# The 64-row level of a 128x128 triangular inverse: two 64 by 64 corner products, or the same products over the whole array

## The chip, the cores and the metric

The kernel runs on one core of a Trainium2 chip. The metric is the device time of one execution in microseconds. Engines are named as the profile names them: PE (TensorE matmuls), PEld (its weight loads), DVE (VectorE), ACT (ScalarE), POOL (GpSimd) and SP (the queue that issues most DMAs).

## The reference, cut to what matters

One hybrid layer: a combined input projection of the normalised input, a differential-attention branch, a gated delta-rule branch, and a gated merge. The change lies in the delta rule. Per chunk of 64 tokens and per head it solves a unit lower triangular system:

```
a_strict = where(tri_strict, (k_beta @ k^T) * gamma, 0)          # 64 x 64 per chunk and head
sol      = triangular_solve(a_strict + eye, rhs, lower=True)
v_new    = u - w @ state;   o = q_dec @ state + a_intra @ v_new
state    = state * g_last + k_tail^T @ v_new
```

The kernel takes the rows in tiles of 128 tokens (`NT` = 8 tiles, 4 heads each), so that it inverts a 128x128 triangular matrix per tile and head, as one step of the recurrence.

## The kernel before, in words

**Stages.** Projection tiles (three matmul passes of 128x512 each over a high and a low part of the weights, lines 1139, 1141, 1143), convolution, then the delta stage, from about 228 to 515 us of the span, then attention by heads, the two up-projections and the output projection. In the delta stage, PE works through 17 further projection tiles as "fill": `fill_to(place)` puts so many fill matmuls between two steps of the recurrence, and the numbers in `B_AT` say how many. A step that is ready before its place costs PE its own time only. ACT and POOL follow the same places with `keep_up(place)`: for each fill tile, ACT rounds the weights (`w_hi`, line 745) and POOL makes the rest (`w_lo`, line 607, in `split_lo`), and PE can start a half tile only when its `w_lo` is there.

**The inverse.** DVE multiplies the products of keys by the decays to `U` (line 1752), inverts the 16x16 diagonal blocks by columns (`column`, lines 1783 and 1785), and spreads them into `V` (line 1792). PE then doubles the block size three times:

- the 16-row level, over the whole array: `first_X` transposes `V` (line 1299), ACT stores `X` (905), `level_Y` multiplies `X` by `um`, a masked copy of `U` made on POOL (`level_mask`, line 667; PE line 1306), ACT stores `Y` (911), `level_X` multiplies by `V` (1312), DVE updates `X` (`update_X`, 1823), `level_V` transposes back (1317);
- the 32-row level by 32 by 32 corners (`corners_Y` 1326, `corners_V` 1336 and 1340), which read `U` itself; DVE's `corner_X` (1828) fills `X`;
- the 64-row level by 64 by 64 corners: `corner_Y` (1347) reads `U[0:64, h, 64:128]` as the stationary operand, `take_Y` (911) stores 64 rows, `corner_V` (1353) multiplies them with `V`, `take_corner` (931) stores the corner.

A group of four float32 products appears in the trace as eight loads and eight matmuls.

**What stands around it.** On POOL the order per tile is `carry` (`Sg`, 674), `level_mask` (`um`, 667), `out_pow` (`o_r`, 679), with `split_lo` between them where its place comes. On DVE, after `V` come `carried`, `out_mean`, `norm_out` (`o_f`, line 1816, from POOL's `o_r`; then `on_b`, 1818), `update_X`, `write_y`, `corner_X`, `differences` (`gam`, 1711) and `weights`. ACT does `decay` (888, on `gam`) just before the last `take_Y` of a tile. PE's `out_transpose` (1294) stands behind `level_V`.

Of the kernel before, what the change touches and what calls it, by code (L numbers as in the profile page):

```python
# [37 lines left out]
ACT = mybir.ActivationFunctionType  # L38
AX = mybir.AxisListType

P = 128
SEQ, DM = 1024, 1024
NT = SEQ // P
NK = DM // P
HALF = 512
CHUNK = 64
SUB32 = 32
HEADS = 4
# [10 lines left out]
BLK = 16  # L59
N_BLK = P // BLK  # L60
LEVELS = 3
# [14 lines left out]
def hybrid_block(nc, x, norm_w, w_in, da_q_gain, da_k_gain, da_lambda, da_out_gain, conv_w,  # L76
                 gdn_a_log, gdn_dt_bias, gdn_norm_w, w_up_da, w_up_gdn, w_out, out):
    ctx = ExitStack()
    with ctx:
        def sig(name, per=1, lead=0):  # L80
            return Signal(ctx.enter_context(nc.semaphore(name)), per, lead)

        def sb(scope, name, shape, dt=F32):
            return scope.enter_context(nc.sbuf_tensor(name, shape, dt))
# [33 lines left out]
        PS = ctx.enter_context(nc.psum_tensor("PS", [P, 8, HALF], F32))  # L118


        scope = ExitStack()
# [9 lines left out]
        scope_ab = ExitStack()  # L131
        conv_out = sb(scope_ab, "conv_out", [P, 12, SEQ])
        S = sb(scope_ab, "S", [P, HEADS, P])
        masks = sb(scope_ab, "masks", [P, P])
        mask_neg = sb(scope_ab, "mask_neg", [P, P])
        unit = sb(scope_ab, "unit", [P, BLK])
        neg_unit = sb(scope_ab, "neg_unit", [P, 1])
# [2 lines left out]
        scope = ExitStack()  # L140
# [13 lines left out]
        scope = ExitStack()  # L154
# [9 lines left out]
        U = sb(scope, "U", [P, HEADS, P])  # L164
        um = sb(scope, "um", [P, HEADS, P])
        V = sb(scope, "V", [P, HEADS, P])
        X = sb(scope, "X", [P, HEADS, P])
        Y = sb(scope, "Y", [P, HEADS * CHUNK])
        Sg = sb(scope, "Sg", [P, HEADS, P])
        on_b = sb(scope, "on_b", [P, HEADS, P])  # L170
        u_quad = sb(scope, "u_quad", [P, HEADS, 2 * BLK])
# [18 lines left out]
        scope = ExitStack()  # L190
# [24 lines left out]
        scope = ExitStack()  # L215
# [6 lines left out]
        scope = ExitStack()  # L222
# [50 lines left out]
        st_sum = sig("st_sum", 2, lead=4)  # L273
# [17 lines left out]
        u_ready = sig("u_ready")  # L291
# [4 lines left out]
        outer_ready = sig("outer_ready", BLK - 2)  # L296
        v_diag_ready = sig("v_diag_ready", BLK)
        v0_ready = sig("v0_ready")
        um_ready = sig("um_ready")
        x0_T = sig("x0_T")  # L300
        x0_ready = sig("x0_ready")
        y_mm = sig("y_mm", LEVELS)
        y_ready = sig("y_ready", LEVELS)
        x_mm = sig("x_mm", LEVELS - 1)
        x_ready = sig("x_ready", LEVELS - 1)
        v_mm = sig("v_mm", LEVELS)
# [87 lines left out]
        def b_place(t, what):  # L394

            if t < 0:
                return 0 if what == "products" else B_AT[what] + B_FIRST - B_STEPS
            if t == NT - 1 and what == "out":
                return B_FIRST + t * B_STEPS + B_AT["X"]
            return B_FIRST + t * B_STEPS + B_AT[what]  # L400
# [63 lines left out]
        def halves(tile, level, which):  # L464

            return tile.rearrange("p h n -> p (h n)").rearrange("p (b two s) -> p b two s", two=2, s=1 << level)[:, :, which, :]
# [112 lines left out]
        def _(pool):  # L579
            made = [0]  # L580

            def link(ins):

                made[0] += 1
                ins.then_inc(consts_ready.sem, 1)
                pool.wait_ge(consts_ready.sem, made[0])
# [18 lines left out]
            def split_lo(pair, b):  # L605
                pool.wait_ge(w_hi_ready.sem, w_hi_ready.at(pair * 2 + b))
                pool.tensor_tensor(w_lo[:, b, :], w_raw[:, b, :], w_hi[:, b, :].bitcast(F32), ALU.subtract)\  # L607
                    .then_inc(w_lo_ready.sem, 1)
# [11 lines left out]
                        split_lo(0, b)  # L620


            link(pool.memset(masks[:, :], 0.0))
            for n in range(2):
                split_lo(n + 1, 0)
                split_lo(n + 1, 1)
                if n > 0:
                    continue
                s = BLK

                second = masks[:, :].rearrange("p (b two s) -> p b two s", two=2, s=s)[:, :, 1, :]
                nb = P // (2 * s)
                link(pool.memset(second, 1.0))
                link(pool.affine_select(out=second, in_=second, compare_op=ALU.is_ge, fill=0.0,
                                        base=0, pattern=[[-2 * s, nb], [0, s]], channel_multiplier=1))
                link(pool.affine_select(out=second, in_=second, compare_op=ALU.is_ge, fill=0.0,
                                        base=s - 1, pattern=[[2 * s, nb], [0, s]], channel_multiplier=-1))
# [17 lines left out]
            def keep_up(place):  # L655

                while events and events[0][0] <= place:
                    _, what, g, b = events.pop(0)
                    if what == "split":
                        split_lo(G_FILL + 1 + g, b)  # L660

            def level_mask(t):

                pool.wait_ge(u_ready.sem, u_ready.at(t))
                if t > 0:
                    pool.wait_ge(y_mm.sem, y_mm.at(t - 1, 1))
                pool.tensor_tensor(um[:, :, :], U[:, :, :], masks[:, :].unsqueeze(1).broadcast_to([P, HEADS, P]),
                                   ALU.mult).then_inc(um_ready.sem, 1)

            def carry(t):  # L670

                pool.wait_ge(eg_ready.sem, eg_ready.at(t))
                pool.wait_ge(s_ready.sem, s_ready.at(t - 1))
                pool.tensor_tensor(Sg[:, :, :], S[:, :, :], egl[:, t % 2, :].unsqueeze(2).broadcast_to([P, HEADS, P]), ALU.mult)\
                    .then_inc(sg_ready.sem, 1)

            def out_pow(t):
                pool.wait_ge(o_ms_ready.sem, o_ms_ready.at(t))
                pool.tensor_tensor(o_r[:, :], o_ms[:, :], neg_half[:, 0:HEADS], ALU.pow).then_inc(o_pow.sem, 1)

            pool.wait_ge(units_ready.sem, N_UNITS)
            for t in range(-1, NT):
                if t > 0:
                    keep_up(b_place(t, "state"))
                    carry(t)
                if t + 1 < NT:
                    keep_up(b_place(t, "products") + 8)
                    level_mask(t + 1)
                if t >= 0:
                    keep_up(b_place(t, "X") + 2)  # L690
                    out_pow(t)
            keep_up(48 * B_TILES)

            def head(h, last):
# [36 lines left out]
        def _(act):  # L731
# [174 lines left out]

            def take_Y(t, n):
                act.wait_ge(y_mm.sem, y_mm.at(t, n))
                rows = slice(CHUNK, P) if n == LEVELS else slice(0, P)
                wide = HEADS * (SUB32 if n == 2 else CHUNK)  # L910
                act.activation(Y[rows, 0:wide], PS[rows, 3, 0:wide], ACT.Copy).then_inc(y_ready.sem, 1)

            def take_corners(t):

# [189 lines left out]
        def _(pe):  # L1104
# [126 lines left out]
            def each_head(fn, signal=None):  # L1231
                for h in range(HEADS):
                    last = fn(h)
                if signal is not None:
                    last.then_inc(signal.sem, 1)
# [64 lines left out]

            def level_Y(t, n):

                pe.wait_ge(um_ready.sem, um_ready.at(t))
                pe.wait_ge(x0_ready.sem, x0_ready.at(t))
                pe.wait_ge(kv_scaled.sem, kv_scaled.at(t))
                each_head(lambda h: pe.matmul(PS[:, 3, h * CHUNK:(h + 1) * CHUNK], um[:, h, :], halves(X[:, h:h + 1, :], 3 + n, 0),
                                              start=True, stop=True), y_mm)

            def level_X(t, n):
                pe.wait_ge(y_ready.sem, y_ready.at(t, n))  # L1310
                pe.wait_ge(at_ready.sem, at_ready.at(t))
                each_head(lambda h: pe.matmul(PS[:, 4, h * CHUNK:(h + 1) * CHUNK], V[:, h, :], Y[:, h * CHUNK:(h + 1) * CHUNK],
                                              start=True, stop=True), x_mm)
# [15 lines left out]
            def corners_V(t):  # L1329
                pe.wait_ge(y_ready.sem, y_ready.at(t, 2))  # L1330
                pe.wait_ge(v_ready.sem, v_ready.at(t, 1))
                for h in range(HEADS):
                    cols = slice(h * SUB32, (h + 1) * SUB32)
                    for b in range(2):
                        r, c = slice(CHUNK * b, CHUNK * b + SUB32), slice(CHUNK * b + SUB32, CHUNK * (b + 1))
                        mm = pe.matmul(PS[r, 5, cols], Y[c, cols], V[c, h, c], start=True, stop=True)
                mm.then_inc(v_mm.sem, 1)
                for h in range(HEADS):
                    cols, c = slice(h * SUB32, (h + 1) * SUB32), slice(SUB32, CHUNK)
                    mm = pe.matmul(PS[c, 4, cols], V[c, h, c], Y[c, cols], start=True, stop=True)  # L1340
                mm.then_inc(x_mm.sem, 1)

            def corner_Y(t):

                pe.wait_ge(x_ready.sem, x_ready.at(t))

                each_head(lambda h: pe.matmul(PS[CHUNK:P, 3, h * CHUNK:(h + 1) * CHUNK], U[0:CHUNK, h, CHUNK:P],
                                              X[0:CHUNK, h, 0:CHUNK], start=True, stop=True), y_mm)

            def corner_V(t):  # L1350
                pe.wait_ge(y_ready.sem, y_ready.at(t))
                pe.wait_ge(v_ready.sem, v_ready.at(t, 2))
                each_head(lambda h: pe.matmul(PS[0:CHUNK, 4, h * CHUNK:(h + 1) * CHUNK], Y[CHUNK:P, h * CHUNK:(h + 1) * CHUNK],
                                              V[CHUNK:P, h, CHUNK:P], start=True, stop=True), v_mm)

            pe.wait_ge(st_sq.sem, st_sq.at(NT - 1))
            pe.wait_ge(g_rows_ready.sem, 1)
# [147 lines left out]
            with pe.Fori(0, 2) as c:  # L1505
                for k in range(NK):
                    b = k % 2
# [525 lines left out]
```

## Time and profile before

| what | value |
|---|---|
| median of 3 runs | 1016.29 us (1014.17 to 1017.73) |
| the profiled execution | 1017.4 us, span 1015.7 us (1.7 us lie outside the span) |
| PE busy | 976.6 us, 96% of the span |
| DVE, ACT, POOL busy | 545.9, 358.7, 272.7 us (54, 35, 27%) |
| granted TensorE clock, mean | 0.994; full level (2.4 GHz) through the whole delta stage |

The page gives busy time per engine, the span in 40 slices, the chain that ended last and the costliest groups of instructions. PE is nearly always busy, so what a change costs is what it adds to or takes from PE's row of instructions, in work or in gaps. That is read from the timeline: the start of one instruction to the start of the next.

### The profile page before, as it was taken

The numbers are of one execution on the slowest core, as the hardware profiler recorded it, in microseconds if no ns is written. First come the engines' busy times: TensorE is split into PE (matmuls) and PEld (weight loads), VectorE is DVE, ScalarE is ACT, GpSimd is POOL, SyncE is SP. The second block draws the span as 40 slices with busy tenths as digits, with TensorE's granted clock in tenths as the row PEclk, the third lists the DMA queues.
The fourth block names the chain that finished last, engine by engine and source line by source line (L and its number), as shares of the span: only waits on it lengthen the run. The fifth ranks groups of instructions, "written<-read, shape, count | busy, mean of one in ns | idle before, by whom it ended". The sixth has DMA issues, their size and how long they took to land. (4 is left out here: it accounts for less than half of the span.)

```text
span 1015.7 us, 16239 instructions
## 1 busy us (share of the span) xinstructions
PE 976.6 (96%) x5515; PEld 798.6 (79%) x5515; DVE 545.9 (54%) x1394; ACT 358.7 (35%) x781; POOL 272.7 (27%) x228
## 2 busy tenths in 40 slices
PE   7999999999999999999999999999998979999998
PEld 7888888887887888888877777777776658887887
DVE  4677776646555664457235554555555556553012
ACT  5332333443342333333333444444434452211100
POOL 4232332542212222222242132132213112222221
PEclk9999999999999999999999999999999989999999
DMA  6022122121221122021111101101101012224342
GB/s 214 22 52 52 41 52 52 32 55 53 60 63 53 32 64 64 21 74 43 32 35 29 31 21 31 31 21 31 31 21 27 16 62 82 86 72 125 124 133 104
DMA packets 70894, 56.93 MB, mean 56 GB/s; under 512 B 3298, under 2 KB 61884, under 8 KB 70844
## 3 DMA queue, kind: packets, MB, share of 16 engines
q1 hardware_dynamic: 69552, 54.15, 18.6%
q10 hardware_dynamic: 1292, 2.14, 0.8%
q8 instruction: 28, 0.46, 0.2%
q14 instruction: 22, 0.18, 0.1%
HBM read 48.40 MB, written 7.88 MB: 55 GB/s over the span
## 5 line engine op out<-in xcount | busy, mean ns | idle before, releaser
L1139 PE MATMUL PS<-h_hi,w_hi 128*128 128x512 f32 x784 | 318.1, 406 | 1.9 <-DVE h_lo L1562 1.3
L607 POOL TENSOR_TENSOR w_lo<-w_raw,w_hi 128x512 fp32r<-128x512 f32 x130 | 183.5, 1412 | 492.0 <-ACT w_hi L745 491.9
L1143 PE MATMUL PS<-h_hi,w_lo 128*128 128x512 f32 x784 | 314.1, 401 | 0.0
L1141 PE MATMUL PS<-h_lo,w_hi 128*128 128x512 f32 x784 | 312.8, 399 | 0.0
L1139 PEld LDWEIGHTS PS<-h_hi,w_hi 128*128 128x128 f32 x784 | 148.0, 189 | 32.2 <-DVE h_lo L1562 2.0
L1143 PEld LDWEIGHTS PS<-h_hi,w_lo 128*128 128x128 f32 x784 | 148.0, 189 | 27.9
L1141 PEld LDWEIGHTS PS<-h_lo,w_hi 128*128 128x128 f32 x784 | 147.9, 189 | 26.1
L745 ACT ACTIVATE w_hi<-w_raw 128x512 fp32r<-128x512 f32 x130 | 81.6, 629 | 195.6 <-PE PS L1143 130.5
L713 POOL TENSOR_TENSOR at_s<-at_s,neg_half 128x1 f32<-128x1 f32 x32 | 17.6, 551 | 169.8 <-DVE at_s L1940 169.8
L1048 ACT ACTIVATE prob<-PS,nm,r_qk 128x128 f32<-128x128 f32 (+7 forms) x64 | 52.6, 826 | 18.1 <-DVE nm L1909 17.7
L1621 DVE SCALAR_TENSOR_TENSOR acc<-pre,cw,acc 128x1024 f32<-128x1024 f32 x36 | 57.2, 1588 | 1.3
L1139 PE MATMUL PS<-y_hi,w_hi 128*128 128x512 f32 x128 | 51.5, 402 | 1.9 <-DVE y_lo L1963 1.9
L1059 ACT ACTIVATE probT<-PS 128x128 f32<-128x128 f32 (+7 forms) x32 | 20.8, 651 | 91.8 <-PE PS L1462 91.8
L1937 DVE TENSOR_SCALAR at_s<-at_s 128x1 f32<-128x1 f32 x32 | 6.8, 214 | 86.1 <-ACT o_junk L1065 86.1
L1143 PE MATMUL PS<-y_hi,w_lo 128*128 128x512 f32 x128 | 51.4, 401 | 0.0
L1141 PE MATMUL PS<-y_lo,w_hi 128*128 128x512 f32 x128 | 51.3, 401 | 0.0
L1520 PE MATMUL PS<-w_hi,h_hi 128*128 128x512 f32 x128 | 49.9, 390 | 0.4 <-DVE zv L1993 0.4
L1522 PE MATMUL PS<-w_hi,h_lo 128*128 128x512 f32 x128 | 49.8, 389 | 0.0
L1521 PE MATMUL PS<-w_lo,h_hi 128*128 128x512 f32 x128 | 49.8, 389 | 0.0
L2010 DVE TENSOR_TENSOR out_sb<-PS,x_res 128x512 f32<-128x512 f32 x16 | 10.8, 692 | 72.3 <-PE PS L1522 72.3
L1905 DVE TENSOR_REDUCE mx<-PS 128x1 f32<-128x128 f32 (+7 forms) x64 | 45.2, 749 | 4.4 <-PE PS L1442 4.4
L1467 PEld LDWEIGHTS PS<-v_tok,probT 128*128 128x128 f32 x288 | 35.6, 192 | 10.6 <-ACT probT L1059 9.5
(251 smaller groups left out, 1421.2 us busy)
## 6 DMA issues: line engine op xcount, KB each, us to landing
w_raw<-in_w_in SPq DMA_DIRECT2D x98, 256.0 KB, 2.8
x_in<-in_x SPq DMA_DIRECT2D x8, 512.0 KB, 7.9
w_raw<-in_w_out SPq DMA_DIRECT2D x16, 256.0 KB, 3.2
x_res<-in_x SPq DMA_DIRECT2D x8, 512.0 KB, 4.4
out<-out_sb SPq DMA_DIRECT2D x16, 256.0 KB, 2.1
gate_dram<-gate_st SPq DMA_DIRECT2D x7, 512.0 KB, 2.9
gate_a<-gate_dram SPq DMA_DIRECT2D x7, 512.0 KB, 4.2
grow<-g_dram ACTq DMA_DIRECT2D x8, 256.0 KB, 3.5
```

Source lines behind the costliest of these rows:

```text
L607: pool.tensor_tensor(w_lo[:, b, :], w_raw[:, b, :], w_hi[:, b, :].bitcast(F32), ALU.subtract)\
L745: act.activation(w_hi[:, b, :], w_raw[:, b, :], ACT.Copy).then_inc(w_hi_ready.sem, 1)
L1048: act.activation(prob[:, m, 0:n], banks(2 + 2 * m)[:, 0:n], ACT.Exp, bias=nm[:, m:m + 1], scale=r_qk[:, 0, t, m:m + 1], accum_out=l_sum[:, ...
L1139: pe.matmul(dst, w, hi, start=first, stop=False)
L1141: pe.matmul(dst, w, lo, start=False, stop=False)
L1143: mm = pe.matmul(dst, lo_w, hi, start=False, stop=last)
L1467: mm = pe.matmul(PS[:, 6, 0:P], probT[:, k, :], v_tok[:, k, :], start=(k == 0), stop=(k == t))
L1520: pe.matmul(PS[:, t, :], h_hi[:, k, toks], w_hi[:, b, :], start=(k == 0), stop=False)
L1521: pe.matmul(PS[:, t, :], h_hi[:, k, toks], w_lo[:, b, :], start=False, stop=False)
L1522: mm = pe.matmul(PS[:, t, :], h_lo[:, k, toks], w_hi[:, b, :], start=False, stop=(k == NK - 1))
L1621: ins = dve.scalar_tensor_tensor(out=acc[:, :], in0=src, scalar=cw[:, tap:tap + 1], in1=acc[:, :], op0=ALU.mult, op1=ALU.add)
L1905: dve.reduce_max(mx[:, m:m + 1], banks(2 + 2 * m)[:, 0:n], AX.X).then_inc(c_mx.sem, 1)
```

## The change

Both products of the 64-row level become products over all 128 rows and columns of the array. `masks` gets a second 128x128 mask (built by POOL after its split of projection tile 2), which keeps only the 64 by 64 corner of `U`. `level_mask(t, n)` runs twice for each tile: for n = 0 as before, for n = 1 behind `out_pow`, at the place of `level_Y`, once `level_Y` has read `um`; it overwrites `um`. `corner_Y` takes `um` and all rows of `X`, `take_Y` stores 128 rows, and `corner_V` takes 128 columns of `Y`, of which only 64 results are used; so `Y` is made 64 columns wider, and POOL clears these once. The first mask of a tile now waits for all three Y steps of the tile before, the second for the first of its own.

```
-        masks = sb(scope_ab, "masks", [P, P])
+        masks = sb(scope_ab, "masks", [P, 2, P])
-        Y = sb(scope, "Y", [P, HEADS * CHUNK])
+        Y = sb(scope, "Y", [P, (HEADS + 1) * CHUNK])
...
             for n in range(2):
                 split_lo(n + 1, 0)
                 split_lo(n + 1, 1)
-                if n > 0:
-                    continue
-                s = BLK
+                s = (BLK, CHUNK)[n]
...
+            def level_mask(t, n):
+                if n == 0:
+                    pool.wait_ge(u_ready.sem, u_ready.at(t))
+                    if t > 0:
+                        pool.wait_ge(y_mm.sem, y_mm.at(t - 1))
+                else:
+                    pool.wait_ge(y_mm.sem, y_mm.at(t, 1))
+                pool.tensor_tensor(um[:, :, :], U[:, :, :], masks[:, n, :].unsqueeze(1).broadcast_to([P, HEADS, P]),
                                    ALU.mult).then_inc(um_ready.sem, 1)
...
+            pool.wait_ge(st_sum.sem, st_sum.at(2 * HEADS - 1))
+            pool.memset(Y[:, HEADS * CHUNK:], 0.0).then_inc(y_pad.sem, 1)
...
                 if t + 1 < NT:
                     keep_up(b_place(t, "products") + 8)
-                    level_mask(t + 1)
+                    level_mask(t + 1, 0)
                 if t >= 0:
                     keep_up(b_place(t, "X") + 2)
                     out_pow(t)
+                if t + 1 < NT:
+                    keep_up(b_place(t, "Y4"))
+                    level_mask(t + 1, 1)
...
             def take_Y(t, n):
-                rows = slice(CHUNK, P) if n == LEVELS else slice(0, P)
-                act.activation(Y[rows, 0:wide], PS[rows, 3, 0:wide], ACT.Copy).then_inc(y_ready.sem, 1)
+                act.activation(Y[:, 0:wide], PS[:, 3, 0:wide], ACT.Copy).then_inc(y_ready.sem, 1)
...
             def corner_Y(t):
-                each_head(lambda h: pe.matmul(PS[CHUNK:P, 3, h * CHUNK:(h + 1) * CHUNK], U[0:CHUNK, h, CHUNK:P],
-                                              X[0:CHUNK, h, 0:CHUNK], start=True, stop=True), y_mm)
+                pe.wait_ge(um_ready.sem, um_ready.at(t))
+                each_head(lambda h: pe.matmul(PS[:, 3, h * CHUNK:(h + 1) * CHUNK], um[:, h, :], X[:, h, 0:CHUNK],
+                                              start=True, stop=True), y_mm)
             def corner_V(t):
-                each_head(lambda h: pe.matmul(PS[0:CHUNK, 4, h * CHUNK:(h + 1) * CHUNK], Y[CHUNK:P, h * CHUNK:(h + 1) * CHUNK],
-                                              V[CHUNK:P, h, CHUNK:P], start=True, stop=True), v_mm)
+                if t == 0:
+                    pe.wait_ge(y_pad.sem, 1)
+                each_head(lambda h: pe.matmul(PS[:, 4, h * CHUNK:(h + 1) * CHUNK], Y[:, h * CHUNK:(h + 2) * CHUNK],
+                                              V[:, h, CHUNK:P], start=True, stop=True), v_mm)
```

On PE the 64-row level of the first tile stands like this in the kernel before (sizes are those of the output):

```order
L1141 MATMUL PS<-h_lo,w_hi 128x512
L1347 MATMUL PS<-X,U 64x64 x4
L1143 MATMUL PS<-h_hi,w_lo 128x512
L1139 MATMUL PS<-h_hi,w_hi 128x512
L1141 MATMUL PS<-h_lo,w_hi 128x512
L1143 MATMUL PS<-h_hi,w_lo 128x512
L1139 MATMUL PS<-h_hi,w_hi 128x512
L1353 MATMUL PS<-V,Y 64x64 x4
L1141 MATMUL PS<-h_lo,w_hi 128x512
```

In the changed kernel the same stretch of PE reads (its lines lie six to eight further down):

```order
L1147 MATMUL PS<-h_lo,w_hi 128x512
L1353 MATMUL PS<-X,um 128x64 x4
L1149 MATMUL PS<-h_hi,w_lo 128x512
L1145 MATMUL PS<-h_hi,w_hi 128x512
L1147 MATMUL PS<-h_lo,w_hi 128x512
L1149 MATMUL PS<-h_hi,w_lo 128x512
L1145 MATMUL PS<-h_hi,w_hi 128x512
L1361 MATMUL PS<-V,Y 128x64 x4
L1147 MATMUL PS<-h_lo,w_hi 128x512
```

Nothing has moved on PE: the same four products stand between the same fill matmuls, five of these between the two groups, with other operands and sizes. DVE's order is the same in both kernels. On POOL, the stretch from the mask of tile 2 to the mask of tile 3, before, with the semaphores that each instruction waits for:

```order
L667 TENSOR_TENSOR um<-U,masks 128x512 [waits y_mm,u_ready]
L607 TENSOR_TENSOR w_lo<-w_raw,w_hi 128x512 [waits w_hi_ready] x2
L679 TENSOR_TENSOR o_r<-o_ms,neg_half 128x4 [waits o_ms_ready]
L607 TENSOR_TENSOR w_lo<-w_raw,w_hi 128x512 [waits w_hi_ready]
L674 TENSOR_TENSOR Sg<-S,egl 128x512 [waits s_ready,eg_ready]
L607 TENSOR_TENSOR w_lo<-w_raw,w_hi 128x512 [waits w_hi_ready]
L667 TENSOR_TENSOR um<-U,masks 128x512 [waits y_mm,u_ready]
```

And in the changed kernel:

```order
L669 TENSOR_TENSOR um<-U,masks 128x512 [waits y_mm,u_ready]
L608 TENSOR_TENSOR w_lo<-w_raw,w_hi 128x512 [waits w_hi_ready] x2
L681 TENSOR_TENSOR o_r<-o_ms,neg_half 128x4 [waits o_ms_ready]
L669 TENSOR_TENSOR um<-U,masks 128x512 [waits y_mm]
L608 TENSOR_TENSOR w_lo<-w_raw,w_hi 128x512 [waits w_hi_ready]
L676 TENSOR_TENSOR Sg<-S,egl 128x512 [waits s_ready,eg_ready]
L608 TENSOR_TENSOR w_lo<-w_raw,w_hi 128x512 [waits w_hi_ready]
L669 TENSOR_TENSOR um<-U,masks 128x512 [waits y_mm,u_ready]
```

One instruction is new, the second `um`, right behind `o_r`; all others keep their order.

## Rows read from the trace of the kernel before

**Rows 1.** Page, part 1: busy us, share of the span, instructions, by engine
```profile
PE 976.6 (96%) x5515; PEld 798.6 (79%) x5515; DVE 545.9 (54%) x1394; ACT 358.7 (35%) x781; POOL 272.7 (27%) x228
```
**Rows 2.** Timeline, last tile: start us, us, engine, line, op, tiles, [idle before <-releaser]
```profile
494.03 0.39 PE L1141 MATMUL PS<-h_lo,w_hi 128*128 128x512 f32 x1
494.35 0.54 PEld L1347 LDWEIGHTS PS<-X,U 64*64 64x64 f32 x8 [0.36 <-issue]
...
495.29 0.40 PE L1139 MATMUL PS<-h_hi,w_hi 128*128 128x512 f32 x1
...
496.00 0.40 PE L1139 MATMUL PS<-h_hi,w_hi 128*128 128x512 f32 x1
...
497.28 0.40 PE L1143 MATMUL PS<-h_hi,w_lo 128*128 128x512 f32 x1
```
**Rows 3.** Timeline, the same tile's 16-row level, whole-array products
```profile
484.53 0.39 PE L1141 MATMUL PS<-h_lo,w_hi 128*128 128x512 f32 x1
484.53 1.09 PEld L1306 LDWEIGHTS PS<-X,um 128*128 128x128 f32 x8
...
485.88 0.39 PE L1139 MATMUL PS<-h_hi,w_hi 128*128 128x512 f32 x1
...
486.58 0.39 PE L1139 MATMUL PS<-h_hi,w_hi 128*128 128x512 f32 x1
...
487.94 0.39 PE L1143 MATMUL PS<-h_hi,w_lo 128*128 128x512 f32 x1
```
**Rows 4.** Waits of PE: line waited for, us in total, times, longest us
```profile
PE PS L1353 <- ACT Y L911: 2.2, 2, 1.1
```
**Rows 5.** Timeline, tile 2 (of 0 to 7), before the 64-row level
```profile
321.71 2.94 DVE L1711 SCALAR_TENSOR_TENSOR gam<-grow,token_scalars,mask_neg 128x128 f32<-128x128 f32 x4
...
322.13 1.32 POOL L607 TENSOR_TENSOR w_lo<-w_raw,w_hi 128x512 fp32r<-128x512 f32 x1 [7.46 <-ACT w_hi L745]
...
325.34 0.38 ACT L911 ACTIVATE Y<-PS 64x256 f32<-64x256 f32 x1
...
325.77 0.68 PE L1353 MATMUL PS<-V,Y 64*64 64x64 f32 x8 [1.08 <-ACT Y L911]
```
**Rows 6.** Instructions of the tile um: xcount: ns min/median/max, first and last start
```profile
L667 POOL TENSOR_TENSOR um<-U,masks x8: 1277/1280/1290, 234.2 to 475.5; 128x512 f32<-128x512 f32 x8
```
**Rows 7.** Waits of POOL, columns as in Rows 4
```profile
POOL w_lo L607 <- ACT w_hi L745: 491.9, 109, 16.1
```
**Rows 8.** Instructions of the tile masks, columns as in Rows 6
```profile
L634 POOL TENSOR_SCALAR_AFFINE_SELECT masks<-masks x1: 1032/1032/1032, 42.6 to 42.6; 128x64 f32<-128x64 f32 x1
L636 POOL TENSOR_SCALAR_AFFINE_SELECT masks<-masks x1: 1249/1249/1249, 43.7 to 43.7; 128x64 f32<-128x64 f32 x1
```
**Rows 9.** Timeline, tile 4: a DVE instruction beside one of POOL
```profile
378.94 1.29 POOL L607 TENSOR_TENSOR w_lo<-w_raw,w_hi 128x512 fp32r<-128x512 f32 x1 [4.18 <-ACT w_hi L745]
379.11 1.14 DVE L1810 TENSOR_TENSOR o_ms<-o_ms,token_scalars 128x4 f32<-128x4 f32 x1
```
**Rows 10.** Timeline, tile 2, behind its `level_Y`
```profile
313.66 1.02 POOL L679 TENSOR_TENSOR o_r<-o_ms,neg_half 128x4 f32<-128x4 f32 x1
314.07 0.39 ACT L911 ACTIVATE Y<-PS 128x256 f32<-128x256 f32 x1 [1.24 <-PE PS L1306]
314.71 0.16 DVE L1816 TENSOR_TENSOR o_f<-o_r,token_scalars 128x4 f32<-128x4 f32 x1 [3.72 <-POOL o_r L679]
314.90 0.69 DVE L1818 TENSOR_TENSOR on_b<-PS,o_f 128x512 f32<-128x512 f32 x1
...
316.13 0.42 DVE L1823 TENSOR_TENSOR X<-X,PS 128x256 f32<-128x256 f32 x1 [0.54 <-PE PS L1312]
...
316.92 0.60 PE L1317 MATMUL PS<-ident,X 128*128 128x128 f32 x4
```
**Rows 11.** Timeline, tile 7: `V` and its first transposes
```profile
482.20 0.69 DVE L1792 TENSOR_TENSOR V<-v_diag,block_of 128x512 f32<-128x512 f32 x1
...
483.17 0.60 PE L1299 MATMUL PS<-ident,V 128*128 128x128 f32 x4
```

More of the change, by code:

```diff
@@ L298, in hybrid_block @@
         v0_ready = sig("v0_ready")
-        um_ready = sig("um_ready")
+        um_ready = sig("um_ready", 2)
+        y_pad = sig("y_pad")
         x0_T = sig("x0_T")
@@ L620, in _ @@
                         split_lo(0, b)
-            link(pool.memset(masks[:, :], 0.0))
+            link(pool.memset(masks[:, :, :], 0.0))
             for n in range(2):
@@ L626, in _ @@
                 split_lo(n + 1, 1)
-                if n > 0:
-                    continue
-                s = BLK
-                second = masks[:, :].rearrange("p (b two s) -> p b two s", two=2, s=s)[:, :, 1, :]
+                s = (BLK, CHUNK)[n]
+                second = masks[:, n, :].rearrange("p (b two s) -> p b two s", two=2, s=s)[:, :, 1, :]
                 nb = P // (2 * s)
@@ L660, in keep_up @@
                         split_lo(G_FILL + 1 + g, b)
[L662 to L667, printed above, removed]
+            def level_mask(t, n):
[6 more added lines that the diff above has]
+                pool.tensor_tensor(um[:, :, :], U[:, :, :], masks[:, n, :].unsqueeze(1).broadcast_to([P, HEADS, P]),
                                    ALU.mult).then_inc(um_ready.sem, 1)
@@ L1301, in level_Y @@
             def level_Y(t, n):
-                pe.wait_ge(um_ready.sem, um_ready.at(t))
+                pe.wait_ge(um_ready.sem, um_ready.at(t, 1))
                 pe.wait_ge(x0_ready.sem, x0_ready.at(t))
```

## The prediction

> **What bounds the kernel now.** I read the page's first part first: PE is busy in 96% of the span [rows 1], and no other engine in more than 54%. So the question for each edit is what it does to PE's row of instructions. A list of waits cannot show the price of the corners, because PE does not wait for anybody there; the timeline can. The reader should look at the starts. In the delta stage, PE runs fill matmuls that start 0.23 to 0.24 us apart: from 485.88 to 486.58 there are three steps, 0.70 us [rows 3]. The price of a group of small products between two fill matmuls is therefore the distance from the start of the last fill matmul before it to the start of the second one behind it, less two plain steps (0.47 us). I take the second one behind, since the first is itself distorted by the switch.
>
> By this reading, the narrow `corner_Y` of the last tile costs 495.29 - 494.03 - 0.47 = 0.79 us and the narrow `corner_V` 497.28 - 496.00 - 0.47 = 0.81 us [rows 2]. The other tiles read the same to 0.02 us, except for `corner_V` of tiles 2 and 6, which waited for ACT's `Y` (2.2 us in two times) [rows 4]. About 0.36 us of a narrow group is a gap in front of it that the profile puts down to no releaser ("issue") [rows 2].
>
> **The change on PE.** The trace has the new form already: `level_Y` and `level_X` of the 16-row level are four float32 products with a 128x128 stationary operand and 64 moving columns, which is what `corner_Y` and `corner_V` become. They cost 485.88 - 484.53 - 0.47 = 0.88 us and 487.94 - 486.58 - 0.47 = 0.89 us [rows 3]. The two forms trade one thing for another: the whole-array group has no gap in front, its first load starts together with the last fill matmul, but its eight loads take 1.09 us against 0.54 us [rows 2, 3]. Net, a wide pair costs 0.88 + 0.89 - 0.79 - 0.81 = 0.17 us more than a narrow pair. Six tiles in which PE waits for nobody: **+1.0 us**.
>
> In tiles 2 and 6 PE has been idle for 1.08 us when `corner_V` may start [rows 5], so the gap in front of the narrow group was hidden in the wait already, and taking it away gives nothing back. From the first load to the second fill matmul behind, the narrow group takes 495.29 - 494.35 = 0.94 us and the wide one 485.88 - 484.53 = 1.35 us, 0.41 more [rows 2, 3]. The 0.09 us of `corner_Y` vanish in the wait there, because ACT's `Y` comes late for another reason: DVE's `differences` took 2.94 us beside POOL's `w_lo`, and ACT's `decay`, which stands ahead of `take_Y`, waited for that [rows 5]. The 0.41 is an upper end, since part of the 1.35 is the load's wait for the fill matmul in front of it; the lower end is the 0.17 of the other tiles. I take 0.3 for each of the two: **+0.6 us**.
>
> By the Trainium skill ("TensorEngine Tiling (Array Packing)", Key Properties), a change of the tiling mode, from 128x128 to 64x64 and back, drains TensorE, so that whole-array products save the drains. The gap of 0.36 us in front of each narrow group agrees with that [rows 2]. If the saved gap were the whole effect, this would be a gain; that result is the second rival below, and the rows of the wide form speak against it.
>
> **The change on POOL.** Eight more masks of 1.28 us each [rows 6], 10.2 us of POOL. The cover: POOL waits 491.9 us in all for ACT's `w_hi` ahead of its splits [rows 7], and the new mask stands behind `level_Y`, so that what it waits for comes with the step at whose place it stands. Queued behind it are `split_lo`, which PE waits for half a projection tile later (24 fill matmuls, 5.6 us), and `Sg`. The 64-row level comes 24 fill matmuls and five other groups later, 8 us or more, so `corner_Y`'s new wait on `um` ends early. If that cover were gone, each mask would cost up to its 1.28 us. I cost it at nothing. Building the second mask once takes what the first took, about 1.0 + 1.2 us and two memsets [rows 8], behind the split of projection tile 2, inside POOL's waits: nothing. The clearing of `Y`'s last columns is one memset long before its use: nothing. `take_Y` has the same number of elements per row: nothing. The memory of the two wider tiles is not on any path.
>
> **What POOL does to DVE.** A DVE instruction that runs beside one of POOL can stall: `o_ms` in tile 4, on 128x4 elements, took 1.14 us beside a `w_lo`, and ended 0.02 us after it [rows 9], while `o_f`, of the same form, takes 0.16 us alone [rows 10]. The instructions of DVE that read PSUM beside POOL keep their times elsewhere in the trace. So where does the new mask meet a DVE instruction of the first kind? It starts when POOL's `o_r` is done and `level_Y` has ended, whichever is later. In the other tiles PE is later, and `o_f` is done or under way by then. In tile 2 `level_Y` ended at about 314.05 (ACT's `Y` starts at 314.07), and `o_r` at 314.68: the mask follows `o_r` at once, and `o_f`, at 314.71, comes a moment behind it [rows 10]. It then stalls until about 0.14 us before the mask's end, 315.80. `on_b` starts 0.19 us later (315.99), takes 0.69 us, and `update_X`, 0.42 us, ends at about 317.05 in place of 316.55. PE's `level_V` loads about 0.23 us before its matmul at 316.92, at 316.69 [rows 10], so it is 0.35 us late; some 0.15 us of that comes back, since a load from idle has no fill matmul to wait for. Price 0.2 us, between 0 (if `o_f` gets in first) and 0.45. Tile 6 has the same order of events: **+0.4 us** for both.
>
> **The sum.** 1.0 + 0.6 + 0.4 = 2.0 us on PE's row, with bounds of 1.0 + 0.3 + 0 = 1.3 and 1.0 + 0.8 + 0.9 = 2.7. I add 0.1 for tile 1, where ACT's `Y` has the least to spare against a first load that now comes some 0.3 us earlier. The profiled execution has a span of 1015.7 us and took 1017.4; it would become 1017.8 and 1019.5. It lies 1.1 us above the median of 1016.29, which I start from: **1018.4 us**, +0.21%. The clock does not enter: it is at the full level of 2.4 GHz throughout the delta stage, and PE's row there gets denser, not thinner.
>
> **Rivals.**
> - *Only PE's own price.* `o_f` wins its race, and the wide group behind a wait costs no more than elsewhere: 8 x 0.17 = 1.4 us, 1017.7. For it: the starts in rows 10 are 0.03 us apart. Against it: in rows 9 DVE stalled although POOL had begun shortly before.
> - *The drains are all that counts* (faster). If wide groups cost what narrow ones do without their gaps, 16 x 0.36 = 5.8 us are saved: 1010.5. Against it: the wide rows have no gap and still cost 0.88.
> - *The collision moves away.* In tiles 2 and 6 the late `differences` hang on the moment at which POOL's split begins: 0.4 us after DVE's start [rows 5]. If the shifts above part them, the two waits of 1.1 us go: 2.1 - 2.2 - 0.3, so about 1015.9. Against it: both hang on PE's places and would shift together.
> - *`V` comes too late in tiles 3 and 7* (slower). In tile 7 `V` is done at 482.89, and PE loads it at about 482.94 [rows 11]: 0.05 us to spare, and about as little in tile 3. It decides from one further DVE stall in the 30 or so dependent small instructions ahead of `V`: 1.14 - 0.16 = 0.98 us [rows 9, 10], so up to 0.9 us in each of the two tiles, 1.8 in all, and 2.1 + 1.8 = 3.9 gives 1020.2. For it: each POOL instruction in that chain already costs about that. Against it: the new mask is not in that chain, and the splits that are shift with PE.
>
> **How the numbers follow.** The forecast has 0.62, only PE's own price 0.15, the collision that moves away 0.08, late `V` 0.12, the drains alone 0.03. A measurement of this kernel tells apart about 0.3%, 3.05 us. The three runs shown spread by 1.8 us on either side, and I give a difference of medians 1.2 us. The forecast (2.1 us) is then beyond 3.05 us in a quarter of its chance (0.15), the first rival in a tenth (0.01), late `V` in three quarters (0.09): slower 0.26. Faster: the drains, 0.03. Within 0.3%: 0.71. The range goes from the collision case to somewhat beyond late `V`: 1015.7 to 1020.8; outside lie the drains, and tails of the others, 0.2 in all.
>
> **What would show each step.** In the changed profile, the distance over both groups of the 64-row level should be 1.35 us, as in rows 3, with no gap in front, and the matmul's price 0.88 us in the six undisturbed tiles. `corner_V` should still wait for ACT's `Y` in tiles 2 and 6, by 1.0 us. `o_f` should take about 1.2 us there, and `level_V` should wait 0.2 to 0.4 us for DVE. POOL's `um` should be there 16 times at 1.28 us, with no wait of PE for `um` or `w_lo`. I am wrong if the wide groups cost other than 0.88 us, if PE waits for `um`, or if the waits of tiles 2 and 6 are gone or spread to others.

## The result, and the profile after

| | median us (lowest to highest, runs) | profiled execution |
|---|---|---|
| before | 1015.42 (1014.03 to 1018.0, 22) | 1017.4, span 1015.7 |
| after | 1017.65 (1015.71 to 1019.52, 22) | 1017.48, span 1015.8 |

The ratio after to before is 1.0018, with a 95% interval of 1.0012 to 1.0025: the changed kernel is 1.2 to 2.5 us slower, 1.8 us by the ratio and 2.2 us by the medians. That is a small loss, within the 0.3% that the prediction counted as the same.

The first part of the page after (columns as in [rows 1]):

```profile
PE 976.5 (96%) x5515; PEld 803.0 (79%) x5515; DVE 548.1 (54%) x1394; ACT 358.6 (35%) x781; POOL 285.7 (28%) x240
```

Against [rows 1], PE's busy time over the whole span and its number of instructions have not moved. POOL has 13.0 us more: eight new masks of 1.28 us, the building of the second mask and the clearing. PEld has 4.4 us more, since a load of 128 columns takes the place of one of 64. So the loss does not show in these totals; the starts show it. The delta stage, from the last fill matmul ahead of tile 0's `level_Y` to the last one ahead of the last `update` (the products of `v_new`), in PE's timeline of the kernel before:

```profile
247.47 0.39 PE L1141 MATMUL PS<-h_lo,w_hi 128*128 128x512 f32 x1
...
503.65 0.39 PE L1139 MATMUL PS<-h_hi,w_hi 128*128 128x512 f32 x1
```

and of the kernel after:

```profile
246.70 0.39 PE L1147 MATMUL PS<-h_lo,w_hi 128*128 128x512 f32 x1
...
504.93 0.39 PE L1145 MATMUL PS<-h_hi,w_hi 128*128 128x512 f32 x1
```

The stage went from 256.18 to 258.23 us, +2.05. The spans of these two executions differ by 0.1 us only, because the parts ahead of and behind the stage came out 0.8 and 1.2 us shorter in this execution of after. The change leaves PE's instructions there as they were, and the last section says what varies. The busy times of the stage alone (us; PE, PEld, DVE, ACT, POOL busy and counts; granted clock; DMA share; GB/s), before:

```profile
247.47:503.65 256.18, 253.77 (x1798) 213.59 (x1797) 141.54 (x618) 92.32 (x260) 58.86 (x49) 1.00 0.18 51
```

and after:

```profile
246.70:504.93 258.23, 255.96 (x1799) 220.14 (x1797) 143.50 (x618) 92.24 (x260) 69.09 (x57) 1.00 0.18 51
```

Within the stage PE's busy time does grow, by 2.2 us; in the total, the shorter parts around the stage hid that. The granted clock is 1.00 in both, so the clock has no part in the 2.05 us. **The length of this stage, not the span of one execution, is the measure for the experiments below.**

In the last tile, the two wide groups of after (timeline, columns as in [rows 2], the places of [rows 2]):

```profile
495.14 0.39 PE L1147 MATMUL PS<-h_lo,w_hi 128*128 128x512 f32 x1
495.15 1.09 PEld L1353 LDWEIGHTS PS<-X,um 128*128 128x128 f32 x8
...
496.50 0.39 PE L1145 MATMUL PS<-h_hi,w_hi 128*128 128x512 f32 x1
...
497.20 0.39 PE L1145 MATMUL PS<-h_hi,w_hi 128*128 128x512 f32 x1
497.20 1.09 PEld L1361 LDWEIGHTS PS<-V,Y 128*128 128x128 f32 x8
...
498.55 0.39 PE L1149 MATMUL PS<-h_hi,w_lo 128*128 128x512 f32 x1
```

They look as [rows 3] do: no gap, the load beside the last fill matmul, 1.36 and 1.35 us from start to start, so 0.89 and 0.88 us by the reading of the prediction, against 0.79 and 0.81 [rows 2].

PE's waits after (columns as in [rows 4]), two of the list:

```profile
PE PS L1361 <- ACT Y L917: 2.0, 2, 1.0
...
PE PS L1305 <- DVE V L1800: 1.0, 1, 1.0
```

The two waits for ACT's `Y` are still there, in tiles 2 and 6, at 1.0 in place of 1.1 us [rows 4]. PE waits nowhere for `um`. The wait for the first tile's `V`, 1.0 us, was 0.8 before; that one lies ahead of the stretch measured above.

Tile 2 of after, behind its `level_Y`, where [rows 10] stood:

```profile
313.25 1.02 POOL L681 TENSOR_TENSOR o_r<-o_ms,neg_half 128x4 f32<-128x4 f32 x1
...
314.23 1.28 POOL L669 TENSOR_TENSOR um<-U,masks 128x512 f32<-128x512 f32 x1
314.30 1.23 DVE L1824 TENSOR_TENSOR o_f<-o_r,token_scalars 128x4 f32<-128x4 f32 x1 [3.72 <-POOL o_r L681]
...
316.17 0.41 DVE L1831 TENSOR_TENSOR X<-X,PS 128x256 f32<-128x256 f32 x1
...
316.64 0.42 PEld L1323 LDWEIGHTS PS<-ident,X 128*128 128x128 f32 x4 [0.42 <-DVE X L1831]
...
321.48 2.94 DVE L1719 SCALAR_TENSOR_TENSOR gam<-grow,token_scalars,mask_neg 128x128 f32<-128x128 f32 x4
...
325.11 0.38 ACT L917 ACTIVATE Y<-PS 128x256 f32<-128x256 f32 x1
...
325.55 0.97 PEld L1361 LDWEIGHTS PS<-V,Y 128*128 128x128 f32 x8 [1.45 <-ACT Y L917]
325.55 1.10 PE L1361 MATMUL PS<-V,Y 128*128 128x64 f32 x8 [1.01 <-ACT Y L917]
```

Here is a chain to read downwards. The new mask follows `o_r` at once and begins 0.07 us before DVE's `o_f`, which then takes 1.23 us in place of 0.16 and ends 0.02 us after the mask. `on_b` and `update_X` come later by that, and PE's `level_V` waits 0.42 us for `X`. Further down is the other collision, `differences` at 2.94 us as in [rows 5], and behind it the wide `corner_V`, which waits for ACT's `Y`.

### The profile page after: what moved, and what is told of

The parts are those of the page before. It is cut to its first block and busy times, and to the rows that moved or that the text cites. A ratio compares the mean times of both kernels' runs of the same rounds, so it can differ in the third digit from the quotient of the medians.

```text
span 1015.8 us, 16259 instructions
## 1 busy us (share of the span) xinstructions
PE 976.5 (96%) x5515; PEld 803.0 (79%) x5515; DVE 548.1 (54%) x1394; ACT 358.6 (35%) x781; POOL 285.7 (28%) x240
```

## The experiments

Prices are read as in the prediction: start of the last fill matmul ahead, to start of the second one behind, less 0.47 us.

### Which part of the change costs what: the products, the mask, one product

**Products alone.** The wide products of after, but without the second mask: `corner_Y` reads `U` itself, which changes what stands in rows of `Y` that it leaves unmasked, not the work. Against after:

```diff
-                    level_mask(t + 1, 1)                        # POOL
-    each_head(lambda h: pe.matmul(PS[:, 3, ...], um[:, h, :], X[:, h, 0:CHUNK], ...
+    each_head(lambda h: pe.matmul(PS[:, 3, ...], U[:, h, :], X[:, h, 0:CHUNK], ...
```

> The whole-array products with U itself as the stationary operand of the Y step, and no second mask on POOL. The theory: PE's price stays and only POOL's part goes. Both groups still cost 0.88 to 0.90 us, +1.1 us in the six undisturbed tiles and +0.6 us in tiles 2 and 6, while the level_V pair in tiles 2 and 6 falls back from 1.08 to 1.10 us to 0.88 us: in all 0.4 us under the changed kernel, ratio to the kernel before about 1.0017 against 1.0022. Rival: the second mask, its port and its waits are most of the loss; then this kernel is within 0.0005 of the kernel before.

Measured: median 1017.21 us against 1015.44 of before, ratio 1.0017 (1.0007 to 1.0028); stage 257.84 us, +1.66. The groups cost 0.88 to 0.90 us, and 2.16 and 2.17 us for `corner_V` in tiles 2 and 6, where the wait is 1.01 and 1.02 us. In its tile 2, without the mask (timeline):

```profile
315.16 0.16 DVE L1819 TENSOR_TENSOR o_f<-o_r,token_scalars 128x4 f32<-128x4 f32 x1 [3.73 <-POOL o_r L680]
...
317.12 0.59 PEld L1319 LDWEIGHTS PS<-ident,X 128*128 128x128 f32 x4
```

`o_f` is back at 0.16 us and `level_V` waits for nobody.

**The mask alone.** The narrow products of before, with POOL's second mask and the wait of `corner_Y` for it as in after. Against after:

```diff
-    each_head(lambda h: pe.matmul(PS[:, 3, ...], um[:, h, :], X[:, h, 0:CHUNK], ...
+    each_head(lambda h: pe.matmul(PS[CHUNK:P, 3, ...], U[0:CHUNK, h, CHUNK:P], X[0:CHUNK, h, 0:CHUNK], ...
```

(and `take_Y` and `corner_V` as before)

> The narrow products of the kernel before, but POOL makes the second mask at the same place, and the Y step waits for it without reading it. The theory: +0.4 us, ratio 1.0004: o_f takes 1.2 us in tiles 2 and 6, the level_V pair costs 1.08 to 1.10 us there, the narrow groups 0.80 and 0.81 us, and no wait for um. Rival, that POOL's eight masks cost more than the trace of the changed kernel shows (stalls of DVE in other tiles, late w_lo): over +1.0 us.

Measured: 1015.93 us, ratio 1.0004 (0.9995 to 1.0014); stage 256.57, +0.39. The groups are at 0.79 and 0.81 us, and in tile 2 the collision is there:

```profile
314.71 1.28 POOL L669 TENSOR_TENSOR um<-U,masks 128x512 f32<-128x512 f32 x1
314.77 1.23 DVE L1825 TENSOR_TENSOR o_f<-o_r,token_scalars 128x4 f32<-128x4 f32 x1 [3.73 <-POOL o_r L681]
...
317.11 0.42 PEld L1324 LDWEIGHTS PS<-ident,X 128*128 128x128 f32 x4 [0.42 <-DVE X L1832]
```

The two parts add up: 1.66 + 0.39 = 2.05 us, which is what the stage of after has gained. The mask costs nothing as work of POOL; all of its 0.39 us are the two stalled `o_f`.

**One product.** Only `corner_V` wide, `corner_Y` and `take_Y` of before, no second mask. Against before:

```diff
-    each_head(lambda h: pe.matmul(PS[0:CHUNK, 4, ...], Y[CHUNK:P, h * CHUNK:(h + 1) * CHUNK], V[CHUNK:P, h, CHUNK:P], ...
+    each_head(lambda h: pe.matmul(PS[:, 4, ...], Y[:, h * CHUNK:(h + 2) * CHUNK], V[:, h, CHUNK:P], ...
```

> Only corner_V is a whole-array product; corner_Y and its 64 stored rows are those of before, and there is no second mask. The theory: corner_Y 0.80 us, corner_V 0.89 us in six tiles, and in tiles 2 and 6 the wait of 1.08 us stays and the distance grows by 0.2 to 0.3 us against the 1.96 us of before. Rival, that the switch into the small mode is paid once for both groups and not at each: corner_Y alone would then cost more than 0.80 us.

Measured, one run: 1017.31 us; stage 257.39, +1.21. Its last tile:

```profile
495.03 0.39 PE L1144 MATMUL PS<-h_lo,w_hi 128*128 128x512 f32 x1
...
495.34 0.54 PEld L1349 LDWEIGHTS PS<-X,U 64*64 64x64 f32 x8 [0.36 <-issue]
...
496.29 0.40 PE L1142 MATMUL PS<-h_hi,w_hi 128*128 128x512 f32 x1
...
497.00 0.40 PE L1142 MATMUL PS<-h_hi,w_hi 128*128 128x512 f32 x1
497.00 1.09 PEld L1357 LDWEIGHTS PS<-V,Y 128*128 128x128 f32 x8
...
498.36 0.40 PE L1146 MATMUL PS<-h_hi,w_lo 128*128 128x512 f32 x1
```

The narrow group keeps its gap of 0.36 us and costs 0.79 us, the wide one next to it 0.89: each group pays for its own switch, and there is no joint price of the pair. In tiles 2 and 6 the wide `corner_V` costs 2.24 and 2.25 us against 1.95 before, +0.3, with the wait unchanged at 1.09 us. That is the term "0.3 behind a wait", isolated.

### Is the drain of the switch real, and what offsets it?

The rival "the drains are all that counts" had fallen with the first trace. The remaining question is why a saved gap of 0.36 us buys nothing. The number of products in a group separates a price for each group from a price for each product. Halves issue heads 0 and 1 only (they leave out the corner of heads 2 and 3); doubles issue each product twice.

```diff
-    each_head(lambda h: pe.matmul(...), y_mm)      # corner_Y, and likewise corner_V
+    two_heads(lambda h: pe.matmul(...), y_mm)      # half: h in range(2)
...
+    each_head(lambda h: pe.matmul(...))            # double: the same once more, ahead
```

> The kernel before with the 64-row level made for heads 0 and 1 only (the corner of heads 2 and 3 is left out): two products in a group, four loads, in place of four and eight. If a narrow group is a fixed price for the switch and back, plus its loads at (0.54 - 0.135) / 7 = 0.058 us each, it costs 0.80 - 0.23 = 0.57 us. Rival, no fixed price (0.10 us for each load): 0.40 us.

> The changed kernel with the 64-row level made for heads 0 and 1 only (heads 2 and 3 left out). If a wide group has no fixed price and pays only its loads, at 0.111 us each, it costs 0.89 - 0.45 = 0.44 us, less than the 0.57 us expected of the narrow group of two: with so few products the drain decides and the whole-array form is the cheaper one. Rival, a fixed price here too: over 0.55 us, and the narrow form stays cheaper.

> The kernel before with every product of the 64-row level issued twice in a row, eight products in a group. Fixed price and loads: 0.80 + 8 x 0.058 = 1.26 us for each group. Rival, no fixed price: 1.60 us.

> The changed kernel with every product of the 64-row level issued twice in a row. Loads alone: 0.89 + 8 x 0.111 = 1.78 us for each group, 0.5 us more than the narrow form with as many products, against 0.09 us with four and a gain of 0.13 us with two.

One group of each, in the last tile. Narrow, two products:

```profile
493.14 0.39 PE L1141 MATMUL PS<-h_lo,w_hi 128*128 128x512 f32 x1
...
493.46 0.30 PEld L1352 LDWEIGHTS PS<-X,U 64*64 64x64 f32 x4 [0.36 <-issue]
...
494.17 0.40 PE L1139 MATMUL PS<-h_hi,w_hi 128*128 128x512 f32 x1
```

Wide, two products:

```profile
490.57 0.39 PE L1147 MATMUL PS<-h_lo,w_hi 128*128 128x512 f32 x1
490.57 0.64 PEld L1358 LDWEIGHTS PS<-X,um 128*128 128x128 f32 x4
...
491.48 0.39 PE L1145 MATMUL PS<-h_hi,w_hi 128*128 128x512 f32 x1
```

Narrow, eight products:

```profile
498.53 0.39 PE L1141 MATMUL PS<-h_lo,w_hi 128*128 128x512 f32 x1
...
500.26 0.39 PE L1139 MATMUL PS<-h_hi,w_hi 128*128 128x512 f32 x1
```

Wide, eight products:

```profile
506.41 0.39 PE L1147 MATMUL PS<-h_lo,w_hi 128*128 128x512 f32 x1
...
508.65 0.39 PE L1145 MATMUL PS<-h_hi,w_hi 128*128 128x512 f32 x1
```

| float32 products in the group | 2 (4 loads) | 4 (8 loads) | 8 (16 loads) |
|---|---|---|---|
| narrow, us | 0.57 | 0.80 | 1.27 |
| wide, us | 0.44 | 0.89 | 1.78 |
| stage, us | 256.24; 252.44 | 256.18; 258.23 | 262.69; 270.70 |
| one run of the kernel, us (before 1014.06) | 1016.3; 1012.16 | | 1021.76; 1030.58 |

The stages and the times in the last two rows are narrow; wide. The group prices are those of the undisturbed tiles; all four new ones came out within 0.01 us of what was expected. They lie on two lines: narrow is 0.34 us + 0.058 us for each load, wide is nothing + 0.111 us for each load. They cross at 0.34 / (0.111 - 0.058) = 6.4 loads, a little over three float32 products. Four products are eight loads, above the crossing: 0.80 before, 0.89 after, and for each of the two groups this is the whole effect of the change in six tiles. So a narrow group does pay a fixed price, 0.34 us, and the saving exists for groups of two products (0.57 against 0.44); at four it is eaten by loads that take twice as long.

Nearly all of the fixed price lies in front of the group: the first narrow load starts 0.32 us after the start of the last fill matmul ahead [rows 2], the first wide one 0.01 us after it. That it belongs to the switch, and not to the operands of the 64-row level, another group of the kernel before shows, the 32 by 32 corners of the last tile:

```profile
490.75 0.33 PEld L1326 LDWEIGHTS PS<-X,U 32*32 32x32 f32 x16 [0.36 <-issue]
```

The same gap of 0.36 us stands in front of loads of another size, and in front of every 32 by 32 group of the eight tiles (0.35 to 0.37 us).

The Trainium skill says in "TensorEngine Tiling (Array Packing)", Key Properties, that a change of tiling mode drains TensorE, without a price; the runs agree and put it at 0.34 us. The Trainium skill gives in "TensorE: Matmul & The Clock Gate", LDWEIGHTS (loading the stationary operand), a load's time by its columns, columns / 1.2 ns, by which an estimate is 53 ns for 64 and 107 ns for 128. The slopes of the two lines, 58 and 111 ns a load, agree to within a tenth; the record of one load by itself is longer, 135 and 192 ns in these groups.

The time of the narrow half is no measure of its groups: its stage is as long as that of before (+0.06 us), although its cheaper groups should have made it some 3 us shorter. The timeline of its tile 2 shows why:

```profile
323.55 0.44 PE L1358 MATMUL PS<-V,Y 64*64 64x64 f32 x4 [1.32 <-ACT Y L911]
323.93 0.62 PE L1141 MATMUL PS<-h_lo,w_hi 128*128 128x512 f32 x1
324.34 0.63 PE L1143 MATMUL PS<-h_hi,w_lo 128*128 128x512 f32 x1
```

with the busy times of a stretch there (columns as for the stage above):

```profile
324.40:327.80 3.40, 3.40 (x16) 3.11 (x15) 0.16 (x1) 0.01 (x1) 0.00 (x0) 0.53 0.00 0
```

Behind the wait, the fill matmuls start 0.42 us apart in place of 0.23, and the granted clock is 0.53, so nearly all of the stretch ran at the lower of the two levels, 1.2 GHz. The same happened in tile 6. The 2.2 us by which its one run lies above the one run of before beside it are not from the stage, and two single runs cannot say more. A trace decides here where a total would have misled.

### The waits of tiles 2 and 6, taken away

What makes PE wait there is ACT's order: `decay` stands ahead of the last `take_Y` and itself waits for DVE's late `differences`. The wait goes if `take_Y` comes first.

```diff
-                    if t + 2 < NT:
-                        decay(t + 2)
                     keep_up(b_place(t, "Y6"))
                     take_Y(t + 1, LEVELS)
+                    if t + 2 < NT:
+                        decay(t + 2)
```

On the kernel before:

> The kernel before with one ACT instruction moved: the last take_Y of a tile stands ahead of decay. The theory, by which the 1.08 us waits of tiles 2 and 6 come from ACT standing in decay until DVE's late differences: both waits go, corner_V costs 0.81 us in all tiles, 2.3 us less than before, ratio 0.9977. Rival: the wait only moves, to take_corner or to the weights of the next tile, and the ratio is 1.000.

On the kernel after:

> The changed kernel with the last take_Y of a tile ahead of decay, as in e3. The waits of tiles 2 and 6 go, and with them what the wide form lost behind a wait: both groups at 0.89 and 0.90 us in all eight tiles, 8 x 0.19 + 0.4 + 0.2 us above e3, ratio to the kernel before 1.000 (0.999 to 1.001). Rival, that the wide form is what makes the wait: the waits stay, ratio 1.002.

Measured on before: 1013.36 us, ratio 0.9979 (0.997 to 0.9988); stage 253.85, -2.33. In its tile 2:

```profile
322.06 2.94 DVE L1711 SCALAR_TENSOR_TENSOR gam<-grow,token_scalars,mask_neg 128x128 f32<-128x128 f32 x4
...
323.70 0.38 ACT L911 ACTIVATE Y<-PS 64x256 f32<-64x256 f32 x1 [0.86 <-PE PS L1347]
...
324.97 0.54 PEld L1353 LDWEIGHTS PS<-V,Y 64*64 64x64 f32 x8 [0.37 <-issue]
325.04 0.63 ACT L888 ACTIVATE gam<-gam 128x512 f32<-128x512 f32 x1 [0.96 <-DVE gam L1711]
```

`differences` is as slow as ever, 2.94 us, but `Y` is stored 0.9 us before DVE is done, and `corner_V` costs 0.79 to 0.81 us in every tile. On after: 1014.54 us against 1016.35, ratio 0.9986 (0.9976 to 0.9995), where 0.999 to 1.001 was expected; stage 255.65, 0.53 under before, which would be 0.9995. The times of this set are taken up below. Against the stage of after that is -2.58, more than the 2.33 on before, because the extra 0.31 us of the wide pair in a tile with the wait became 0.17 to 0.19. Between the two kernels with this order, the wide form costs 255.65 - 253.85 = 1.80 us, and 8 x 0.17 + 0.4 is 1.76: no wait for `Y` is left, and the arithmetic of the undisturbed tile and the stalled `o_f` gives nearly all of it. This order with the narrow corners is faster than before by 0.2%, and its stage is 4.4 us shorter than that of after.

### The mask a step later

If `o_f` stalls because the mask starts right behind `o_r`, a mask that waits for `level_X` in place of `level_Y` sets it free.

```diff
-                    pool.wait_ge(y_mm.sem, y_mm.at(t, 1))
+                    pool.wait_ge(x_mm.sem, x_mm.at(t, 1))
```

> The changed kernel, with POOL's second mask waiting for level_X in place of level_Y, 2 us later, so that in tiles 2 and 6 DVE's o_f stands ahead of it. The theory: o_f takes 0.16 us there, the level_V pair 0.88 us, the rest as in the changed kernel, still without a wait for um: 0.4 us less than the changed kernel, ratio to the kernel before about 1.0018 against 1.0022. Rival: another DVE instruction stalls in its place, and the time stays.

Tile 2 of this run:

```profile
315.03 0.16 DVE L1824 TENSOR_TENSOR o_f<-o_r,token_scalars 128x4 f32<-128x4 f32 x1 [3.73 <-POOL o_r L681]
...
316.49 1.29 POOL L669 TENSOR_TENSOR um<-U,masks 128x512 f32<-128x512 f32 x1 [1.49 <-PE PS L1318]
```

The trace does what the theory said: `o_f` at 0.16 us, `level_V` without a wait, stage 257.82 (-0.41 against after). The time did not: 1016.86 us against 1016.35, ratio 1.0004 (0.9994 to 1.0014), as if nearly the whole loss were gone. To see which of the two is to be believed, it ran once more, together with after, beside another set of runs of before.

> The changed kernel itself, beside e12 and the kernel before on one chip. The theory: the delta stage 2.0 to 2.3 us longer than before, ratio 1.0018 to 1.0022. Rival, that e9's 1.0004 is the truth of the late mask and the loss of the changed kernel is mostly the early mask: this kernel then stands 1.4 us above e12.

> e9 again. The theory, by the trace of e9 (delta stage 1.64 us longer than before): ratio 1.0016, 0.4 us under the changed kernel, and e9's 1.0004 was the clock, which was lower in the runs of before that it was compared with (mean 0.9942 against 0.9952). Rival: 1.0004 again, 1.4 us or more under the changed kernel.

Measured: after 1016.97 us, ratio 1.0018 (1.0008 to 1.0029), stage 258.24; the later mask 1017.94 us, ratio 1.0019 (1.0008 to 1.003), stage 257.82. The stage repeats to 0.01 us in both kernels, and the ratio of the later mask moved by 0.0015; its median is now 1.0 us above that of after, where 0.4 us under it was expected. So 1.0004 was scatter: a difference of 0.4 us cannot be read from these times, and can from the trace. The scatter goes with the clock: the later mask had a mean granted clock of 0.9952 against 0.9942 of before in the first set, and 0.9946 against 0.9950 in the second. The first set of before, with a median of 1016.35 us where the other three have 1015.42 to 1015.66, is also the one beside which the other order with wide corners looked better than its stage.

## Why the prediction was right

By its own steps:

- **The reading of a group's price** held. It gave 0.17 us for a wide pair in place of a narrow one; the pairs of after cost 0.89 + 0.88 to 0.90, which is 0.17 to 0.19 more. Six tiles: +1.0 forecast, +1.1 measured. The new form was priced from the kernel's own 16-row level [rows 3], and the copy came out the same.
- **Tiles 2 and 6** were put at 0.3 us each, between 0.17 and 0.41. After has +0.10 in `corner_Y` and +0.21 in `corner_V` (2.16 against 1.95, its wait included): 0.31, and one wide product alone showed the 0.3 too. The mechanism holds as well: what `corner_Y` takes longer comes off the wait (1.01 us for 1.08), and behind the wait the wide group costs 0.28 us more. The halves and the narrow double show it at other lengths: the price of `corner_Y` and the wait add up to 1.87 to 1.90 us in all five kernels (0.43 and 1.47 for the wide half, 0.56 and 1.32 for the narrow half, 0.79 and 1.08 before, 0.89 and 1.01 after, 1.26 and 0.63 for the narrow double).
- **POOL's work at nothing** held: 16 masks of 1.28 us, no wait of PE for them, and none for `w_lo` in the stage (its one wait of 0.3 us in the whole span is there before and after). The list of `um`'s instructions in after:

```profile
L669 POOL TENSOR_TENSOR um<-U,masks x16: 1276/1286/1304, 233.2 to 487.0; 128x512 f32<-128x512 f32 x16
```

- **The stall of `o_f`** held in place and in size: tiles 2 and 6, 1.23 us each (1.2 forecast), 0.42 us of wait in front of `level_V`, of which 0.2 remain in the distance between the fills (1.07 against 0.87 us in tile 2). Forecast 0.4, measured 0.39 with the mask alone.
- **Tile 1** was given 0.1 us and took about 0.02; with only `corner_V` wide it did take 0.10 (0.99 against 0.89 us). Missed the other way: the first tile's wait for `V`, 0.2 us more in after, which no step mentions; see the last section.
- **The sum**: 2.0 + 0.1 forecast, 2.05 in the stage. That the forecast time, 1018.4, lies 0.75 us above the median measured is the start: it began from 1016.29, the median of three runs, and 22 runs of before gave 1015.42. Part of the closeness is luck: the 0.3 and the 0.2 were picked from within ranges of 0.17 to 0.41 and 0 to 0.45, not derived, and both came out within 0.02; the pairs took 0.1 more and tile 1 nearly 0.1 less than forecast.
- **The rivals.** Only PE's own price: fell, since `o_f` lost its race and the wide group behind a wait cost 0.3 us, not 0.09. The drains alone: fell; the fixed price exists, at 0.34 us a group, but is worth a gain only below 6.4 loads. The collision that moves away: fell; both waits stayed, the split and `differences` shifted with PE as the prediction argued. Late `V` in tiles 3 and 7: did not come. In tile 7 PE's `first_X` costs 0.43 us before and after, since `V` moved with PE, and the margin stayed at 0.05 us; in tile 3 it is 0.15 us before and after, not as little as the prediction read it.

What was argued and not tried: that `o_f` would have been spared had POOL been 0.07 us later without another order of work.

## What to carry to other kernels

Price a group of small products that stands between other matmuls from start to start of its neighbours, not by its busy time: here the wide group got rid of 0.36 us of gap and still cost 0.09 us more. A smaller tiling mode that is left and entered again pays a fixed price for each group. For float32 products of these shapes it is worth that with four or eight in a group, and the whole array is the cheaper form with two; at three the two lines lie 0.02 us apart, and that was not run. And before the form of the products is tuned, look at what is queued ahead of their operands: moving one ACT instruction behind another was worth 2.3 us, more than either form of the product.

## What the runs showed of the hardware that was not expected

- **A POOL instruction queued right behind the one that releases DVE won the race each time.** `o_r` releases `o_f` and the mask stands behind `o_r` in POOL's own queue: the mask began 0.07 us earlier in after and 0.06 us earlier with the mask alone, and the 0.16 us instruction took 1.23 us, until the mask was done, in tiles 2 and 6 of every run that has the second mask at this place. Where the mask came 2 us later, or not at all, `o_f` took 0.16 us.
- **Half-level stretches of the clock move between executions.** Behind the delta stage, towards the end of the attention part, the granted clock falls for short stretches. The same 20 us of the span of before and after (columns as for the stage above), before:

```profile
820.00:840.00 20.00, 13.84 (x57) 10.89 (x58) 11.62 (x26) 10.95 (x22) 2.36 (x3) 0.83 0.24 79
```

and after:

```profile
820.00:840.00 20.00, 13.16 (x61) 9.96 (x61) 11.66 (x26) 12.04 (x26) 2.36 (x3) 0.91 0.24 79
```

  The clock was 0.83 and 0.91 over nearly the same work: taken by single microseconds, it falls to 0.50 in two places of before and in one of after. The scatter of about 2 us on either side of the medians goes with the mean clock of a run: in the 29 runs of before that stand beside the first experiments, the four at 0.991 took 1017.9 to 1018.0 us and the four at 0.997 took 1013.96 to 1014.4. This is why a 0.4 us effect needs the trace.
- **The clock can fall behind a wait.** With two narrow products, PE waited 1.3 us in tiles 2 and 6 and ran at the lower level afterwards (0.53); with two wide products it waited 1.47 and 1.46 us in the same tiles and stayed at full level (1.00 from 322 to 328 us). What in the first case made the difference was not separated.
- **The first tile's wait for `V`** is 0.99 to 1.00 us in after, in its repetition, with the products alone, with `corner_V` alone wide and with the wide half, and 0.79 to 0.83 us in before and in all other runs, among them the wide double, the later mask and the other order on ACT with wide corners. It follows no one part of the edit, it is worth 0.2 us at most, and its cause stays open.
